# First expert of a mixture of experts: gathers ahead of the last scatter, lists read back later, two chunks in halves of the rows

**Profiler page.** The page is one execution under the profiler, slowest core; times in us unless marked ns, Lnnn a source line. Parts: engine busy times, 40 slices in busy tenths (PEclk is TensorE's granted clock), DMA queues, the critical chain, the costliest instruction groups (busy, mean ns, idle before and its releaser), DMA issues.

```text
span 2503.4 us, 69434 instructions
## 1 busy us (share of the span) xinstructions
PE 2441.4 (98%) x30564; PEld 2071.1 (83%) x30564; DVE 935.1 (37%) x2584; ACT 628.7 (25%) x1636; POOL 484.7 (19%) x475
## 2 busy tenths in 40 slices
PE   9999999989999999999999999999999999999997
PEld 4555568756666545999999999999999999999995
DVE  2132255377675444253233233233232322332323
ACT  1112131267665234111111111111111111111110
POOL 0000021100000213123213213222222232232322
PEclk9999999999999999999999999999999999999999
DMA  6000063150002733979879879889989889899996
GB/s 220 14 26 15 24 184 98 45 189 1 2 1 77 203 116 134 354 241 308 310 265 312 308 275 311 313 275 315 317 278 322 311 286 315 301 318 311 298 324 243
DMA packets 271005, 535.65 MB, mean 214 GB/s; under 512 B 31503, under 2 KB 82935, under 8 KB 270620
## 3 DMA queue, kind: packets, MB, share of 16 engines
q1 hardware_dynamic: 226652, 474.88, 53.1%
q0 software_dynamic: 33664, 48.71, 8.6%
q10 hardware_dynamic: 10384, 7.58, 1.1%
HBM read 492.75 MB, written 43.48 MB: 214 GB/s over the span
## 4 chain that ended last, share of the span: by engine, by line
PE 62%; DMA 1%; issue 1%; DVE 1%; POOL 0%; ACT 0%; SPq 0%; POOLq 0%; DVEq 0%; ACTq 0%
PE first_out L2514 38%; PE eo L2514 19%; PE eo L2359 2%; PE first_out L2359 2%; DMA cache_rows<-summed_rows 1%; PE first_out L2437 0%; DMA out_xp<-w_up 0%; DMA summed_rows<-window_rows,row_index_cur 0%; POOL summed_rows L2296 0%; PE etp L2383 0%; PE erp L2405 0%; SPq L2265 0%; ACT hT_e L2580 0%; PE erp L2397 0%; PE rankp L2433 0%
## 5 line engine op out<-in xcount | busy, mean ns | idle before, releaser
L2514 PE MATMUL first_out<-rg_oret,cache_rows 128*64 128x128 f32 (+27 forms) x8192 | 496.6, 283 | 0.0
L2514 PE MATMUL first_out<-rg_oret,w_up 128*64 128x128 f32 (+27 forms) x8192 | 496.3, 283 | 0.0
L2514 PEld LDWEIGHTS first_out<-rg_oret,cache_rows 128*64 128x64 f32 x8192 | 489.9, 137 | 2.6 <-DVE rg_oret L2857 0.8
L2514 PEld LDWEIGHTS first_out<-rg_oret,w_up 128*64 128x64 f32 x8192 | 490.0, 137 | 1.7
L2514 PE MATMUL eo<-rg_oret,mixT 128*64 128x128 f32 (+27 forms) x7936 | 484.7, 284 | 0.0
L2514 PEld LDWEIGHTS eo<-rg_oret,mixT 128*64 128x64 f32 x7936 | 475.4, 137 | 4.8 <-DVE rg_oret L2884 2.2
L2296 POOL DMA_INDIRECT summed_rows<-window_rows,row_index_cur x149 | 235.4, 1580 | 1014.9 <-ACT window_rows L2633 979.0
L2879 DVE TENSOR_SCALAR window_rows<-first_out,b_up_cur 128x128 f32<-128x128 f32 (+27 forms) x256 | 93.3, 365 | 893.3 <-PE first_out L2514 892.9
L370 PE MATMUL zp<-w_in,xnT 128*128 128x512 f32 (+3 forms) x816 | 299.8, 522 | 0.9 <-DMA w_in<-in_w_in 0.5
L2647 ACT ACTIVATE window_rows<-window_rows 128x128 f32<-128x128 f32 (+27 forms) x256 | 82.1, 321 | 830.2 <-DVE window_rows L2879 830.2
L370 PEld LDWEIGHTS zp<-w_in,xnT 128*128 128x128 f32 x816 | 146.4, 190 | 132.5 <-issue 114.8
(11 more groups left out here) (566 smaller groups left out, 2070.1 us busy)
## 6 DMA issues: line engine op xcount, KB each, us to landing
cache_rows<-in_w_up SPq DMA_DIRECT2D x64, 2048.0 KB
w_up<-in_w_up SPq DMA_DIRECT2D x64, 2048.0 KB, 14.1
mixT<-in_w_down SPq DMA_DIRECT2D x64, 2048.0 KB, 9.0
w_in<-in_w_in SPq DMA_DIRECT2D x3, 2048.0 KB, 12.1
x<-in_x_prompt SPq DMA_DIRECT2D x8, 512.0 KB, 3.8
w_up<-in_x_prompt SPq DMA_DIRECT2D x8, 512.0 KB, 3.7
summed_rows<-window_rows SPq DMA_DIRECT2D x8, 512.0 KB, 2.7
h_rows<-h SPq DMA_DIRECT2D x8, 512.0 KB, 3.6
```

What stands on the lines that cost most here:

```text
L2514: mm = nc.tensor.matmul(out[own], weights[:, own], rows_in, start=start, stop=stop)
```

**Timings so far.**

| what | before |
|---|---|
| time, median of three runs (lowest to highest) | 2506.93 us (2504.3 to 2509.38) |
| the profiled execution's own time, its span | 2505.09 us, 2503.4 us |
| TensorE matmul busy | 2441.4 us, 98% of the span |
| VectorE, ScalarE, GpSimd busy | 37%, 25%, 19% |
| mean granted TensorE clock | 0.991 |
| chain that ended last: TensorE's share, that of the experts' products (line 2514) | 62%, 57% (38% + 19%) |
| DMA, 1013 to 1020 us and 1066 to 1091 us | 390 GB/s, 212 GB/s |

**Reference program.**

```python
def _moe(h, w_router, b_router, w_up, b_up, w_down, b_down):
    logits = (h @ w_router).astype(jnp.float32) + b_router.astype(jnp.float32)
    top_val, top_idx = lax.top_k(logits, TOP_K)            # 4 of 32 experts for each of 1056 rows
    gate = jax.nn.softmax(top_val, axis=-1).reshape(-1)
    ...
    def expert_block(args):
        xblk, e = args
        up = xblk @ w_up[e] + b_up[e]                      # 1024 -> 2048
        x_glu = jnp.minimum(up[..., :D_FF], SWIGLU_LIMIT)
        x_lin = jnp.clip(up[..., D_FF:], -SWIGLU_LIMIT, SWIGLU_LIMIT)
        act = x_glu * jax.nn.sigmoid(SWIGLU_ALPHA * x_glu) * (x_lin + 1.0)
        return act @ w_down[e] + b_down[e]                 # 1024 -> 1024
    ...
    yb = yb * slot_gate[:, None].astype(yb.dtype)
    return jax.ops.segment_sum(yb, slot_tok, num_segments=T + 1)[:T]
```

**Modification.** GpSimd issues the first expert's four gathers before the scatter of the sample's pairs, which came first until now. The waits for all scatters leave the queue of SyncE, and all small loads of the lists are issued by ScalarE. VectorE prepares the lists after the third chunk of the first expert (`row_lists`), ScalarE takes the gate columns there, and TensorE spreads the lists after the fourth chunk instead of the first. Chunks 0 and 1 of the first expert are computed first for rows 0 to 63, which need two of the four gathers, and then for rows 64 to 127 (`first_chunks`). Of the fillers, three ahead of the first row list are gone, and nine ahead of the first expert become three.

```diff
--- before.py
+++ after.py
@@ -2226,9 +2226,6 @@
             sp.wait_ge(s_h, NT)
             for b in range(4):
                 sp.dma_start(k.h_dram[S:T, 256 * b:256 * b + 256], h[0][32 * b:32 * b + 32, 0:256]).then_inc(s_hs, 16)
-            sp.wait_ge(s_sc, 16 * (PT * TOPK + 1))
-            load_first_slots(sp, e0, (0, 1))
-            load_slots(sp, 0)
             for b in range(4):
                 sp.dma_start(k.acc_dram[S:T, 256 * b:256 * b + 256], x2[0][32 * b:32 * b + 32, 0:256]).then_inc(s_st[0], 16)
             for a in range(2):
@@ -2239,6 +2236,7 @@
             load_down(e0)
             sp.wait_ge(s_n, 1)
             last = ordered_expert(sp, LAST)
+            sp.wait_ge(s_sc, 16 * (PT * TOPK + 1))
             sp.dma_start(last_slots, k.slot_dram[bass.ds(last, 1), 0:P, :].rearrange("o p w -> (o p) w")).then_inc(s_ls, 16)
             sp.dma_start(last_bias, i["b_down"][0][bass.ds(last, 1), :]).then_inc(s_ls, 16)
             for n in range(1, NE):
@@ -2301,16 +2299,15 @@
                 for j in range(TOPK):
                     nc.gpsimd.indirect_dma_start(out=slots, out_offset=at_rows(dest[:, t, j:j + 1]),
                                                  in_=pair[:, t, j, :], in_offset=None).then_inc(s_sc, 16)
-            pool.wait_ge(s_d, NT)
-            pool.wait_ge(s_pd, 1)
-            nc.gpsimd.indirect_dma_start(out=slots, out_offset=at_rows(dest_s[:]), in_=pair_s[:], in_offset=None).then_inc(s_sc, 16)
-
             placed = lambda n: (lambda a: idx_n[:, n % 4, a:a + 1])
             pool.wait_ge(s_st[0], 32 * 4)
             pool.wait_ge(s_st[1], 32 * 4)
             pool.wait_ge(s_hs, 64)
             pool.wait_ge(s_fx, 1)
             gather(0, lambda a: idx_first[:, a:a + 1], groups_of[0])
+            pool.wait_ge(s_d, NT)
+            pool.wait_ge(s_pd, 1)
+            nc.gpsimd.indirect_dma_start(out=slots, out_offset=at_rows(dest_s[:]), in_=pair_s[:], in_offset=None).then_inc(s_sc, 16)
             nc.gpsimd.memset(yT, 0.0)
             nc.gpsimd.memset(got_o[:], 0.0).then_inc(s_z, 1)
             pool.wait_ge(s_ix, 2)
@@ -2485,7 +2482,6 @@
             pe.wait_ge(s_fc, 1)
             nc.tensor.matmul(first_ranks, ones[:], before_first, start=True, stop=False)
             nc.tensor.matmul(first_ranks, B[:, at["before"]], of_first, start=False, stop=True).then_inc(s_fr, 1)
-            keep_clock(3)
             pe.wait_ge(s_fh, 1)
             for t in range(NT):
                 for q in range(4):
@@ -2514,9 +2510,25 @@
                     mm = nc.tensor.matmul(out[own], weights[:, own], rows_in, start=start, stop=stop)
                 return mm
 
+            def first_chunks():
+                pe.wait_ge(s_u[0], 32)
+                for side in range(2):
+                    rows_in = slice(64 * side, 64 * side + 64)
+                    pe.wait_ge(s_hT, 2 * side + 2)
+                    for c in range(2):
+                        for h in range(2):
+                            w0 = c * P
+                            for kk in range(KC):
+                                mm = product(up[c][:, h, rows_in], U[0][:, h, kk, w0:w0 + P], hT[:, kk, rows_in], kk == 0, kk == KC - 1)
+                        if side == 1:
+                            mm.then_inc(s_up, 1)
+
             def expert(n, N):
+                first_one = isinstance(n, int) and n == 0
+                if first_one:
+                    first_chunks()
                 need(pe, s_hT, groups(n + 1))
-                for c in range(8):
+                for c in range(2 if first_one else 0, 8):
                     if c % 4 == 0:
                         need(pe, s_u[c // 4], 32 * n + 32)
                     need(pe, s_ln, n * 8 + max(c - 1, 0))
@@ -2525,7 +2537,7 @@
                         for kk in range(KC):
                             mm = product(up[c % 2][:, h, :N], U[c // 4][:, h, kk, w0:w0 + P], hT[:, kk, :N], kk == 0, kk == KC - 1)
                     mm.then_inc(s_up, 1)
-                    if isinstance(n, int) and n == 0 and c == 0:
+                    if isinstance(n, int) and n == 0 and c == 3:
                         spread_slots()
                 if isinstance(n, int) and n == LAST:
                     pe.wait_ge(s_wd[0], n * 16 + 16)
@@ -2553,7 +2565,7 @@
                         mm = product(dn[d % 2][:, :N], Dn[:, kk // 4, kk % 4, d * P:d * P + P], aT[:, kk, :N], kk == 0, kk == KC - 1)
                     mm.then_inc(s_dn, 1)
 
-            keep_clock(9)
+            keep_clock(3)
             for n in range(NE):
                 expert(n, RUN_WIDTHS[n])
             overflow(pe, lambda b: expert(b + NE, OB))
@@ -2622,10 +2634,14 @@
             last.then_inc(s_pd, 1)
             nc.scalar.activation(spare[:, 1:2], eps[:], ACT.Sigmoid)
             act.wait_ge(s_sc, 16 * (PT * TOPK + 1))
-            load_first_slots(act, ordered_expert(act, 0), (2, 3))
-            load_slots(act, 1)
-            act.wait_ge(s_ix, 2)
-            nc.scalar.copy(gate, spread[:, 8 * NE:16 * NE]).then_inc(s_gc, 1)
+            load_first_slots(act, ordered_expert(act, 0), range(4))
+            for h_ in range(2):
+                load_slots(act, h_)
+
+            def gate_columns():
+                act.wait_ge(s_ix, 2)
+                nc.scalar.copy(gate, spread[:, 8 * NE:16 * NE]).then_inc(s_gc, 1)
+                act.wait_ge(s_gc, 1)
 
             def scaled(n, gate, ng):
                 for a in range(ng):
@@ -2636,8 +2652,9 @@
 
             def body(n, N, e, behind=None):
                 need(act, s_yT, n * 8)
-                if isinstance(n, int):
-                    nc.scalar.copy(gate_n[:, n % 2], gate[:, bass.ds(e * 8, 8)]).then_inc(s_gn, 1)
+                own_gates = lambda: nc.scalar.copy(gate_n[:, n % 2], gate[:, bass.ds(e * 8, 8)]).then_inc(s_gn, 1)
+                if isinstance(n, int) and n > 0:
+                    own_gates()
                 if isinstance(n, int) and n == LAST:
                     act.wait_ge(s_gn, behind + 1)
                     scaled(behind, placed(behind), groups_of[behind])
@@ -2645,6 +2662,9 @@
                 for c in range(8):
                     need(act, s_gl, n * 8 + c + 1)
                     nc.scalar.activation(sg[:, c % 2, :N], gl[:, c % 2, :N], ACT.Sigmoid, scale=ALPHA).then_inc(s_sg, 1)
+                    if isinstance(n, int) and n == 0 and c == 2:
+                        gate_columns()
+                        own_gates()
                     if behind is not None and c == 2 and n < LAST:
                         act.wait_ge(s_gn, behind + 1)
                         scaled(behind, placed(behind), groups_of[behind])
@@ -2656,7 +2676,6 @@
                     need(act, s_dn, n * 8 + d + 1)
                     nc.scalar.activation(yT[:, d, :N], dn[d % 2][:, :N], ACT.Identity, bias=bd[:, d:d + 1]).then_inc(s_yT, 1)
 
-            act.wait_ge(s_gc, 1)
             act.wait_ge(s_z, 1)
             for n in range(NE):
                 if n == 1:
@@ -2883,6 +2902,8 @@
                     need(dve, s_gm, n * 8 + c + 1)
                     V.scalar_tensor_tensor(out=aT[:, c, :N], in0=ln[:, b, :N], scalar=1.0 + LIMIT, in1=gm[:, b, :N],
                                            op0=ALU.min, op1=ALU.mult).then_inc(s_a, 1)
+                    if isinstance(n, int) and n == 0 and c == 2:
+                        row_lists()
                     if last_one and c in (5, 6):
                         rows_in_order(16, (ORDER[0:3], ORDER[3:5])[c - 5])
                     if behind is not None and c == 1 and not last_one:
@@ -2890,6 +2911,19 @@
                         if N < RUN_WIDTHS[behind]:
                             dve.wait_ge(s_yr, added(behind + 1))
                             link(V.memset(yT[:, :, N:RUN_WIDTHS[behind]], 0.0))
+
+            def row_lists():
+                dve.wait_ge(s_i0, 64)
+                V.tensor_scalar(idx_n[:, 0, 0:4], slots0[:], 4.0, C[:, at["quarter"]], ALU.mult, ALU.add).then_inc(s_ix, 1)
+                dve.wait_ge(s_il, 32)
+                for h_ in range(2):
+                    for w_ in range(2):
+                        ins = V.transpose(turned[:, h_, w_, :], got[:, h_, :, w_])
+                ins.then_inc(s_tu, 1)
+                dve.wait_ge(s_rp, 1)
+                link(V.tensor_scalar(idx[:], spread[:, 0:8 * NE], 4.0, C[:, at["quarter"]], ALU.mult, ALU.add))
+                prepare(1, e1)
+                prepare(2, ordered_expert(dve, 2))
 
             def overflow_list():
                 V.memset(nb, 0.0)
@@ -2959,20 +2993,10 @@
             e1 = ordered_expert(dve, 1)
             V.tensor_copy(bu_n[:, 0], k.buT[:, bass.ds(e0 * 16, 16)]).then_inc(s_bu, 1)
             take_x(0, groups_of[0])
-            dve.wait_ge(s_i0, 64)
-            V.tensor_scalar(idx_n[:, 0, 0:4], slots0[:], 4.0, C[:, at["quarter"]], ALU.mult, ALU.add).then_inc(s_ix, 1)
-            dve.wait_ge(s_il, 32)
-            for h_ in range(2):
-                for w_ in range(2):
```

(7 more changed lines are left out.)

**After the run.** About level: a run takes 0.20% more time than it did.

The kernel became slower: 2512.65 us (median of 20 runs, 2503.10 to 2517.13) against 2506.87 us (20 runs, 2503.09 to 2513.31). The ratio is 1.0020, with a 95% interval of 1.0013 to 1.0027.

What follows compares the result with a forecast made beforehand. TensorE was taken to bound the kernel from the first expert on. Starting 4.7 us earlier, with halves at 8.0 instead of 7.3 us, left 4.0; minus 1 for lists: 2506.9 - 3 = 2504 us, 8 times in 10 between 2500 and 2508.

Steps and rivals of the forecast that it cites:

- the term for the lists: Before the first expert's spread: lists land at 1016 to 1020 us, TensorE wants them near 1019; 1 us taken off.
- the strongest way to a slower kernel: Scatter and lists land late behind weights' loads; TensorE stands some 7 us before the spread: 2510 us; slower by over 0.2%: 0.08.
- The first gather: Ahead of the first expert: only stores of h hold the gathers, landing in 3.6 us; first gather at 999.4, before 1001.03.
- The halves: First expert's chunks 0 and 1: TensorE starts 4.7 us earlier, at about 1004.4; loading weights twice takes 8.0 us, not 7.3.
- What the first expert loses or gains does reach the end: From the first expert on: TensorE's products run almost without a pause, so time saved or lost ahead should reach the end whole.

**Why the prediction was wrong.**

**The outcome: the row lists arrive too late.** The change was forecast to give 2504 us, 3 us less, and the time rose by 5.8 us to 2512.65. The main cause is that the scatter of the sample's pairs was put behind the first expert's gathers, and TensorE, which needs the lists, stood still until they were back. The scatter ran into the load of the weights, which fills the DMA engines (380 to 400 GB/s), and so did the six list loads that wait for it. The scatter took 6.59 us to land, the last list 11.54 us, and TensorE, done with the fourth chunk, stood 5.37 us until the lists were there. The pause left it at the half clock, granted 0.50, which made the spread 0.98 us and the next four chunks 1.79 us longer. Together that is 8.1 of the 8.35 us by which the first expert's stage grew in the trace, from 58.99 to 67.34 us; the stage runs from the VectorE copy that picks the first expert's columns, just ahead of the changed part, to the first product of the second expert. With the lists merely spread three chunks later the stage fell to 59.23 us and the time to 0.9991 of the kernel before (0.9981 to 1.0001; it was 1.0020, 1.0013 to 1.0027). With the scatter alone put back ahead of the gathers the lists landed in about 2 us, the pause was gone and the ratio was 1.0005 (0.9997 to 1.0014); the stage was still 63.40 us, since TensorE then paused twice, 1.93 and 2.25 us, within the half products.

**The step that failed: the term for the lists.** The prediction named this chain of scatter, small loads and a saturated DMA, and gave it 1 us, with 7 us as the strongest way to a slower kernel; pause and slow clock measured 8.1 us. So the mechanism was seen and its size was wrong. The prediction put the scatter at 6.0 us, which was near (6.59). It let the lists land at 1016 to 1020 us; they landed at 1030.4, or 1028.3 when the 2.08 us are taken off by which that execution was late. Some 2.2 us of this came in with the gathers, behind which the scatter was issued at 1009.03 us, 1007.0 without the 2.08, and not at 1004.7. The greater part is the six small loads: from the landing of the scatter to that of the last list the prediction left 5 to 9 us, and it took 1030.38 - 1015.62 = 14.8 us. The loads landed in 7.1 and 10.6 us in the median, against 1.9 and 2.3 us when they run before the weights. The slow clock after a pause, 2.8 us, was not in the sum at all.

**The gathers did not come earlier.** The first gather was forecast 1.6 us earlier, because GpSimd no longer issues the scatter first and only the stores of the sample's rows of h would hold it. It came 8.34 us after the copy that picks the first expert's columns; before it was 7.49. Two things were wrong in this step. The sum took 3.6 us for the landing of h, the median, and nothing from there to the gather; the last of these stores took 3.8 us in the profile of before, and the gather began 0.9 us after the landing where only h held it (998.09 to 998.97 us with the stores of the sum moved away). So no more than 0.5 us was to be had. And after the change the stores of h took 5.3 us to land. With the scatter back in front, GpSimd stood idle for 1.04 us between the scatter and the first gather, which came at 8.36 us: the order of issue was worth nothing there. Why h landed late is open. The transfers ahead of it in the same queue moved at 112 GB/s in 3 us in which they had 376 before; with the stores of the sum moved away the gather came at 7.66 us, but with them in place it came anywhere from 7.79 to 9.68 us in five other kernels.

**The halves.** Two chunks in halves of the rows were forecast to start TensorE 4.7 us earlier and to cost 0.7 us. The start came 2.5 us earlier, and 2 x 3.95 us for the half products instead of 7.0 us cost 0.9 us, about as assumed. What was missed took the rest: 0.54 us for the fourth group, whose gather now meets the weights, 0.84 us in which TensorE paused without a wait in the program, and a first pass that began at the half clock (4.20 us instead of 3.95). The fourth chunk ended at 1025.58 us; the old order, shifted by the 2.08 us and without its spread, would have ended it at 1009.08 + 3.65 + 3 x 3.51 + 2.08 = 1025.3. Nothing was left of the head start.

**What held.** What the first expert loses or gains does reach the end, since the profile shows no wait of TensorE later: from the first product of the second expert to the end the kernel took 2503.4 - 1052.53 = 1450.9 us before and 2513.0 - 1062.96 = 1450.0 us after, and with the pause removed the time fell with the stage. The fillers were not the cause: with all of them back TensorE started 5.6 us later and its spread of the lists was over at the same moment, 37.4 us after the copy in both, and the ratio stayed at 1.0020.

**What to carry to other kernels.**

A small dependent transfer should be issued before a large load fills the DMA engines, and what it costs the work behind it should be measured before it is moved: here the same loads took 2 us ahead of the weights and 7 to 11 us behind them, and the scatter in front did not delay the gathers. When work is moved later, its consumer should be moved by as much as the transfer can grow, and a pause of TensorE should be priced with the slow clock that follows it. When a wait is to be shortened by reordering, look first at what else that wait hangs on; the gathers hung on stores, and freeing the engine gave them nothing.

**What the runs showed of the hardware that was not expected.**

TensorE seems to have run out of instructions. Products of 64 rows go at 31 ns each (128 in 3.95 us), and while the weights kept the DMA engines full TensorE paused in the middle of such a run, without a wait in the program: 0.84 us in the changed kernel, 1.93 and 2.25 us when the scatter was put back ahead, 128 weight loads and 128 products apart. A 16 KB packet on the instruction queue began 2.4 to 2.6 us before each of these two restarts. With the lists spread later, the packet began 2.5 us before the product that would have waited, and no pause came. The first of these pauses shrank to 0.54 us, and the second did not come, when the weights' load was held back; none came with products of 128 rows, which take 7.0 us for 128. That a code block's fetch under load takes longer than 3.95 us is the reading that fits all of these; it was not measured by itself. The Trainium skill, "Runtime: NRT & Kernel Launch", section "Instruction fetch mechanics", says that engines refill their instructions in blocks of 16 KiB, 256 instructions, which the trace bears out: 16 KB, and pauses 256 instructions apart. It calls the crossing of a block mostly hidden; here it was not.

A pause of 5.37 us cost another 2.8 us, since the granted clock went to 0.50 toward its end and came back only some 5.5 us after work had resumed at 1030.95 us.
